# State-space scan: sums of log decays with the triangle stationary, four heads per product

## The chip, the cores and the metric

One core of a Trainium2 chip runs the whole kernel. The metric is device time in microseconds (us), the median over runs of the same program. The engines are TensorE (PE, whose weight loads are shown as PEld), VectorE (DVE), ScalarE (ACT) and GpSimd (POOL), each with its own queue of instructions; SyncE (SP) issues the transfers. They wait for each other at semaphores.

## The reference, cut to what matters

Four transformer-like layers run one after the other on 512 tokens; the change lies in the third one, a chunked state-space scan (Mamba-2 form): 32 heads of 64 channels in 4 groups, 4 chunks of 128 tokens. For each chunk and head it needs the sums of the log decay between two tokens, masked to the lower triangle, and their exponentials:

```python
def segsum(a):
    t = a.shape[-1]
    ar = jnp.broadcast_to(a[..., :, None], a.shape + (t,))
    ar = jnp.where(jnp.tril(jnp.ones((t, t), dtype=bool), -1), ar, 0.0)
    cs = jnp.cumsum(ar, axis=-2)
    return jnp.where(jnp.tril(jnp.ones((t, t), dtype=bool), 0), cs, -jnp.inf)
...
    lmat = jnp.exp(segsum(a)).astype(dt_)
    cb = jnp.einsum("bclgn,bcsgn->bgcls", cm, bm)
    y_diag = jnp.einsum("bgrcls,bcsgrp->bclgrp", cb[:, :, None] * lmat, x)
```

## The kernel before, in words

All matrices of weights are used as a pair of fp32r tiles, a rounded one (w_hi) and what it lacks (w_lo), so that each product of activations and weights is three fp32r passes: lines 985 to 987 (512 columns at a time) and 976 to 978 (256 columns) in this stage. For every half of a weight slot ACT makes w_hi (line 1903), then POOL makes w_lo (line 728, and 849 elsewhere), then PE may use it.

The scan runs over 16 units u, chunk i of group g with u = 4g + i, in 18 steps; the dense products of the stage (x, B, C and z of all groups, and the first part of the output) are cut in pieces and dealt out between the parts of the scan by a table (SCAN_FILL, scan_parts). Six half slots of them come ahead of the scan (PROLOGUE). In step s each engine has its own fixed order:

- PE: segments(s), pieces, carried(s-1) and within(s-1), pieces, chunk_products(s) (line 999), own_state(s-1), turn_back(s-2), pieces.
- POOL: weigh_x(s) (lines 753, 755), w_lo of the halves that ended in the first part of the step (low_half), place_decays(s+1) (line 738), decay_x(s) (line 763), w_lo of the halves that ended later.
- ACT: the exponentials of the segments (line 1743), SiLU of z (line 1720), w_hi, norms.
- DVE: convolutions, mask_products and weights(s) (line 2308), add_y(s-1) (lines 2318 to 2323), carry_state, y_low, gate (line 2347), scale_y (line 2355).

The sums are made by PE. log_decay holds the log decay of all tokens and heads. For a unit, place_decays(u) multiplies, for each of the two halves q of its eight heads, the strict triangle `after` with the log decays of four heads, into root[q]; one POOL instruction per half. segments(u) then makes eight fp32 products, each with one head's 128x128 matrix as the stationary operand and the triangle `upto` streaming 128 wide; four of them fill a bank, and ACT takes its exponential. A half waits for its own POOL signal (seg_in). Each of these products leaves two records in the trace, 16 per unit. Sums over whole chunks come once before the scan from line 1061, and the first use of POOL for the decays waits for dt_step, which DVE raises.

Of the kernel before, what the change touches and what calls it, by code (L numbers as in the profile page):

```python
# [18 lines left out]
ALU = mybir.AluOpType  # L19
ACT = mybir.ActivationFunctionType  # L20
AX_X = mybir.AxisListType.X
F32 = mybir.dt.float32
F32R = mybir.dt.float32r

P = 128
S = 512
NT = S // P
# [10 lines left out]
MH = 32  # L38
MG = 4
# [81 lines left out]
N_CONSTS = 20  # L121
# [19 lines left out]
def build(nc, t, out, sublayers=8):  # L141

    with ExitStack() as ctx:
# [30 lines left out]
        after = place("after", [P, P])  # L174
# [4 lines left out]
        cols = place("cols", [P, NSTACK * P])  # L179
        mod = place("mod", [P, 96])  # L180
# [10 lines left out]
        sq = [place(f"sq{j}", [P, S]) for j in range(2)]  # L191
        root = [place(f"root{j}", [P, S]) for j in range(2)]
# [86 lines left out]
        y_carried = place("y_carried", [P, S], offset=dist_off)  # L279

# [195 lines left out]
        PROLOGUE = 6  # L476
# [240 lines left out]
        def scan_pool(pool):  # L717
# [13 lines left out]
            def place_decays(u):  # L731

                g, i = divmod(u, NT)
                for q in range(2):
                    if u >= 1:
                        pool.wait_ge(seg_summed, 2 * (u - 1) + q + 1)
                    h0 = HPG * g + 4 * q
                    pool.tensor_tensor(root[q][:].rearrange("p (j l) -> p j l", l=P),
                                       after[:].unsqueeze(1).to_broadcast([P, 4, P]),
                                       log_decay[:, i, h0:h0 + 4].unsqueeze(2).to_broadcast([P, 4, P]), ALU.mult  # L740
                                       ).then_inc(seg_in, 1)
# [24 lines left out]
            pool.wait_ge(dt_step, 3)  # L766
# [17 lines left out]
        def _(pool):  # L784
# [18 lines left out]
            then(pool.memset(after[:], 1.0))  # L803
# [4 lines left out]
            then(pool.affine_select(out=after[:], in_=after[:], compare_op=ALU.is_gt, fill=0.0, base=0,  # L808
# [123 lines left out]
        def ssm_pe(pe, take, freed, one_cm, slot_cm, h_chunk, follows):  # L932
# [68 lines left out]
            def segments(u):  # L1001

                for q in range(2):
                    pe.wait_ge(seg_in, 2 * u + q + 1)
                    take(4 + q, seg_exp, 2 * u + q + 1)
                    for j in range(4):
                        ins = pe.matmul(bank[4 + q][:, P * j:P * j + P], root[q][:, P * j:P * j + P], upto[:],  # L1007
                                        start=True, stop=True)
                    ins.then_inc(seg_summed, 1)
# [42 lines left out]
            for d in range(PROLOGUE):  # L1052
                for f in range(8):
                    piece(d, f)
                    if d == 0 and f == 2:
                        turn_dt()
                if d == 2:
                    pe.wait_ge(dt_step, 3)
                    take(5, decay_ready, 1)
                    for j, tri in enumerate((upto, after, ones)):  # L1060
                        ins = pe.matmul(bank[5][:, P * j:P * j + P], tri[:], log_decay[:].rearrange("p i h -> p (i h)"),
                                        start=True, stop=True)
                    ins.then_inc(decay_sums, 1)
# [617 lines left out]
        def ssm_act(act, round_half):  # L1681
# [32 lines left out]
            def gate_silu(d):  # L1714

                kind, g, r, c = dense(d)
                j, m = divmod(r, 2)
                act.wait_ge(w_used, 2 * (n0 + 1 + d // 2) + m + 1)
                at = S * g + SLOT_W * j
                act.activation(z_tok[:, 2 * m:2 * m + 2, at:at + SLOT_W], bank[d % 3][:].rearrange("p (i w) -> p i w", i=2),  # L1720
                               ACT.Silu).then_inc(z_ready, 1)
# [528 lines left out]
        def ssm_dve(dve, link):  # L2250
# [12 lines left out]
                                     op0=ALU.mult, op1=ALU.mult).then_inc(dt_step, 1)  # L2263

# [103 lines left out]
            convolve_ended(range(PROLOGUE))  # L2368
# [576 lines left out]
```

## Time and profile before

| | us |
|---|---|
| median of 3 runs | 2839.55 |
| lowest, highest | 2838.43, 2848.16 |
| span of the profiled execution | 2849.3 |
| PE busy in the profiled execution | 2693.0 |
| VectorE, ScalarE, GpSimd busy | 1150.2, 1076.1, 1236.4 |
| granted clock of PE, mean | 0.962 |

The profiled execution is known by its span alone, from its first to its last instruction; no separate time is given for it. Its span is 9.7 us over the median and 1.1 us over the highest of the runs. PE is the engine to look at: it is busy for 95% of the span, and an instruction on another engine matters where PE's next one waits for it. "Busy" counts overlapping records, so the time that a product takes in a queue of them is read from start to start. The scan lies from about 1460 to 1792 us of the span.

### The profile page before, as it was taken

The numbers are of one execution on the slowest core, as the hardware profiler recorded it, in microseconds if no ns is written. First come the engines' busy times: TensorE is split into PE (matmuls) and PEld (weight loads), VectorE is DVE, ScalarE is ACT, GpSimd is POOL, SyncE is SP. The second block draws the span as 40 slices with busy tenths as digits, with TensorE's granted clock in tenths as the row PEclk, the third lists the DMA queues.
The fourth block names the chain that finished last, engine by engine and source line by source line (L and its number), as shares of the span: only waits on it lengthen the run. The fifth ranks groups of instructions, "written<-read, shape, count | busy, mean of one in ns | idle before, by whom it ended". The sixth has DMA issues, their size and how long they took to land.

```text
span 2849.3 us, 34441 instructions
## 1 busy us (share of the span) xinstructions
PE 2693.0 (95%) x13145; PEld 2149.3 (75%) x13145; DVE 1150.2 (40%) x1788; ACT 1076.1 (38%) x1728; POOL 1236.4 (43%) x652
## 2 busy tenths in 40 slices
PE   6997899999999899999999999999999997999998
PEld 5775567888876578888788888888888763788886
DVE  3168743222127632221236656233321488433312
ACT  3333543332237633332345555333322333433321
POOL 2322533444424334444345655444444485444442
PEclk8998989999999899999999999999999998999998
DMA  8654502223321013323221211223323110232321
GB/s 274 212 168 142 177 30 85 93 88 100 102 79 45 31 61 108 97 88 107 78 74 60 74 50 56 89 92 100 103 87 102 63 59 30 69 109 88 99 96 56
DMA packets 275967, 265.16 MB, mean 93 GB/s; under 512 B 20268, under 2 KB 274829, under 8 KB 275853
## 3 DMA queue, kind: packets, MB, share of 16 engines
q1 hardware_dynamic: 275853, 263.59, 29.2%
q8 instruction: 78, 1.28, 0.2%
q14 instruction: 36, 0.29, 0.0%
HBM read 261.47 MB, written 2.10 MB: 93 GB/s over the span
## 4 chain that ended last, share of the span: by engine, by line
PE 81%; DVE 11%; ACT 3%; issue 2%; SPq 1%; POOL 0%; DMA 0%; DVEq 0%; ACTq 0%
PE bank L1253 20%; PE bank L1255 20%; PE bank L1254 20%; DVE bank L2402 3%; PE bank L985 1%; PE bank L1277 1%; PE bank L987 1%; PE bank L986 1%; PE bank L1279 1%; PE bank L1278 1%; PE bank L1007 1%; PE bank L976 1%; PE bank L977 1%; PE bank L978 1%; PE bank L1357 1%
## 5 line engine op out<-in xcount | busy, mean ns | idle before, releaser
L849 POOL TENSOR_TENSOR w_lo<-w_raw,w_hi 128x1024 fp32r<-128x1024 f32 (+1 forms) x364 | 864.0, 2384 | 1276.0 <-ACT w_hi L1903 739.3
L1253 PE MATMUL bank<-h_hi,w_hi 128*128 128x512 f32 x1632 | 644.1, 395 | 19.1 <-DVE h_lo L2558 12.4
L1254 PE MATMUL bank<-h_lo,w_hi 128*128 128x512 f32 x1632 | 639.8, 392 | 0.0
L1255 PE MATMUL bank<-h_hi,w_lo 128*128 128x512 f32 x1632 | 639.4, 392 | 0.0
L1903 ACT ACTIVATE w_hi<-w_raw 128x1024 fp32r<-128x1024 f32 (+1 forms) x232 | 233.7, 1021 | 481.7 <-PE bank L1255 436.9
L1253 PEld LDWEIGHTS bank<-h_hi,w_hi 128*128 128x128 f32 x1632 | 309.6, 190 | 88.7 <-issue 19.7
L1254 PEld LDWEIGHTS bank<-h_lo,w_hi 128*128 128x128 f32 x1632 | 309.5, 190 | 65.8 <-issue 1.7
L1255 PEld LDWEIGHTS bank<-h_hi,w_lo 128*128 128x128 f32 x1632 | 309.3, 190 | 65.4
L1253 PE MATMUL bank<-a_hi,w_hi 128*128 128x512 f32 x704 | 273.9, 389 | 0.0
L1254 PE MATMUL bank<-a_lo,w_hi 128*128 128x512 f32 x704 | 273.9, 389 | 0.0
L1255 PE MATMUL bank<-a_hi,w_lo 128*128 128x512 f32 x704 | 273.9, 389 | 0.0
L2648 DVE TENSOR_TENSOR tmp<-sq,bank 128x512 f32<-128x512 f32 x88 | 60.6, 688 | 513.4 <-PE bank L1255 513.4
L2097 ACT ACTIVATE w_hi<-w_raw 128x1024 fp32r<-128x1024 f32 x176 | 183.2, 1055 | 170.7 <-PE bank L1255 170.7
L2652 DVE TENSOR_TENSOR a_lo<-tmp,a_hi 128x512 f32 x88 | 171.4, 1967 | 7.0 <-ACT a_hi L2112 7.0
L728 POOL TENSOR_TENSOR w_lo<-w_raw,w_hi 128x1024 fp32r<-128x1024 f32 x38 | 90.9, 2398 | 153.7 <-ACT w_hi L1903 153.7
L1254 PEld LDWEIGHTS bank<-a_lo,w_hi 128*128 128x128 f32 x704 | 132.1, 188 | 27.7
L1255 PEld LDWEIGHTS bank<-a_hi,w_lo 128*128 128x128 f32 x704 | 132.1, 188 | 27.4
L1253 PEld LDWEIGHTS bank<-a_hi,w_hi 128*128 128x128 f32 x704 | 132.1, 188 | 27.3
L2107 ACT ACTIVATE sq<-bank 128x512 f32<-128x512 f32 x44 | 26.4, 599 | 186.1 <-DVE tmp L2648 185.9
L2402 DVE SCALAR_TENSOR_TENSOR bank<-u_pad,cols,bank 128x512 f32<-128x512 f32 x125 | 94.5, 756 | 4.5
L2666 DVE TENSOR_TENSOR x_cm<-bank,x_cm 128x512 f32<-128x512 f32 x16 | 11.1, 692 | 197.6 <-PE bank L1255 197.6
L2668 DVE SCALAR_TENSOR_TENSOR x_cm<-bank,mod,x_cm 128x512 f32<-128x512 f32 x16 | 12.0, 751 | 195.2 <-PE bank L1255 195.2
(385 smaller groups left out, 4392.5 us busy)
## 6 DMA issues: line engine op xcount, KB each, us to landing
ada_w<-in_ada_w_dram SPq DMA_DIRECT2D x96, 512.0 KB, 6.1
w_raw<-in_ffn_gate_dram SPq DMA_DIRECT2D x22, 1024.0 KB, 5.3
w_raw<-in_ffn_up_dram SPq DMA_DIRECT2D x22, 1024.0 KB, 5.3
w_raw<-in_ffn_w_gate_dram SPq DMA_DIRECT2D x22, 1024.0 KB, 5.3
w_raw<-in_ffn_w_up_dram SPq DMA_DIRECT2D x22, 1024.0 KB, 5.2
w_raw<-in_ffn_down_dram SPq DMA_DIRECT2D x16, 1024.0 KB, 5.1
w_raw<-in_ssm_w_in_dram SPq DMA_DIRECT2D x16, 1024.0 KB, 5.3
w_raw<-in_ffn_w_down_dram SPq DMA_DIRECT2D x16, 1024.0 KB, 5.1
```

The costliest lines, as they stand in the source:

```text
L728: pool.tensor_tensor(w_lo[n % 2][:, :, half], w_raw[n % 2][:, :, half], w_hi[n % 2][:, :, half].bitcast(F32), ALU.subtract).then_inc(w_spl ...
L849: pool.tensor_tensor(w_lo[parity][:, 0:nk, half], w_raw[parity][:, 0:nk, half], w_hi[parity][:, 0:nk, half].bitcast(F32), ALU.subtract).th ...
L976: pe.matmul(out_, a_hi_, b_hi_, start=k == 0, stop=False)
L977: pe.matmul(out_, a_lo_, b_hi_, start=False, stop=False)
L1253: pe.matmul(dst[m][:], hi, src_hi(k0 + k), start=first and k == 0, stop=False)
L1254: pe.matmul(dst[m][:], hi, src_lo(k0 + k), start=False, stop=False)
L1255: ins = pe.matmul(dst[m][:], lo, src_hi(k0 + k), start=False, stop=last and k == nk - 1)
L1903: act.activation(w_hi[n % 2][:, 0:nk, half], w_raw[n % 2][:, 0:nk, half], ACT.Copy).then_inc(w_rounded, 1)
L2097: act.activation(w_hi[par][:, :, half], w_raw[par][:, :, half], ACT.Copy).then_inc(w_rounded, 1)
L2402: link(dve.scalar_tensor_tensor(out=acc[:] if k < k1 - 1 else v, in0=u_pad[:, c, k:k + S], scalar=tap(k), in1=acc[:], op0=ALU.mult, op1=AL ...
L2648: dve.tensor_tensor(tmp[q][:], sq[q][:], bank[2 + q][:], ALU.mult).then_inc(gated, 1)
L2652: dve.tensor_tensor(a_lo[:, bass.ds(i * 2 + q, 1), :], tmp[q][:].unsqueeze(1), hi, ALU.subtract).then_inc(a_ready, 1)
```

## The change

- DVE rounds log_decay into a new fp32r tile log_hi (a copy of 128x128) and, once the products over whole chunks have read log_decay (decay_sums), puts log_decay minus log_hi back into log_decay, between the third and the fourth convolution of the prologue.
- place_decays multiplies the triangle `upto` with log_hi and with the rest: two POOL instructions per half instead of one, four per unit. They write fp32r tiles: place_hi where root lay, and the low ones in a part of z_tok that is not yet written (units 0 to 12) or in spent buffers of B (units 13 to 15). One signal is raised per half, after its second instruction. POOL's first one now waits for dt_step 5.
- segments makes two fp32r products per half, 512 wide, with the constant triangle `after` as the stationary operand, four heads streaming; the second adds the low part to the first in the bank. Four products per unit instead of eight.
- The new homes of tiles bring waits: POOL at units 0 and 13, ACT ahead of the first SiLU of z of the last group.
- `after` is an fp32r tile, made from `ones` without its own memset, log_hi lies over mod and its neighbours, which are not used any more by then.

```diff
-        after = place("after", [P, P])
+        after = place("after", [P, P], F32R)
...
+        log_hi = place("log_hi", [P, NT, MH], F32R, offset=mod_off)
+        place_hi = [place(f"place_hi{j}", [P, S], F32R, offset=root_off + j * S * 4) for j in range(2)]
+        z_low = [in_big(f"z_low{j}", [P, S], 8 * j + 6, F32R) for j in range(2)]
+        b_low = [in_big(f"b_low{j}", [P, S], 64 + 4 * j, F32R) for j in range(2)]
+        LOW_IN_Z = NT * (MG - 1) + 1
...
                 for q in range(2):
                     if u >= 1:
                         pool.wait_ge(seg_summed, 2 * (u - 1) + q + 1)
+                    elif q == 0:
+                        pool.wait_ge(dt_turned, 1)
+                    if u == LOW_IN_Z and q == 0:
+                        pool.wait_ge(st_summed, 3 * (MG - 1))
+                        pool.wait_ge(cb_summed, NT * (MG - 1))
                     h0 = HPG * g + 4 * q
-                    pool.tensor_tensor(root[q][:].rearrange("p (j l) -> p j l", l=P),
-                                       after[:].unsqueeze(1).to_broadcast([P, 4, P]),
-                                       log_decay[:, i, h0:h0 + 4].unsqueeze(2).to_broadcast([P, 4, P]), ALU.mult
-                                       ).then_inc(seg_in, 1)
+                    for part, logs in ((place_hi[q], log_hi[:].bitcast(F32)), (place_low(u, q), log_decay[:])):
+                        ins = pool.tensor_tensor(part[:].rearrange("p (j l) -> p j l", l=P),
+                                                 upto[:].unsqueeze(1).to_broadcast([P, 4, P]),
+                                                 logs[:, i, h0:h0 + 4].unsqueeze(2).to_broadcast([P, 4, P]), ALU.mult)
+                    ins.then_inc(seg_in, 1)
...
-            pool.wait_ge(dt_step, 3)
+            pool.wait_ge(dt_step, 5)
             place_decays(0)
...
-                    for j in range(4):
-                        ins = pe.matmul(bank[4 + q][:, P * j:P * j + P], root[q][:, P * j:P * j + P], upto[:],
-                                        start=True, stop=True)
-                    ins.then_inc(seg_summed, 1)
+                    pe.matmul(bank[4 + q][:], after[:], place_hi[q][:], start=True, stop=False)
+                    pe.matmul(bank[4 + q][:], after[:], place_low(u, q)[:], start=False, stop=True).then_inc(seg_summed, 1)
...
+                if g == MG - 1 and j == 0 and m == 0:
+                    act.wait_ge(seg_summed, 2 * LOW_IN_Z)
...
+            dve.wait_ge(dt_step, 3)
+            dve.tensor_copy(log_hi[:], log_decay[:]).then_inc(dt_step, 1)
...
-            convolve_ended(range(PROLOGUE))
+            convolve_ended(range(3))
+            dve.wait_ge(dt_step, 4)
+            dve.wait_ge(decay_sums, 1)
+            dve.tensor_tensor(log_decay[:], log_decay[:], log_hi[:].bitcast(F32), ALU.subtract).then_inc(dt_step, 1)
+            convolve_ended(range(3, PROLOGUE))
```

On POOL, ahead of unit 5 (step 4 of the scan), the order before is this: w_lo of a z half, the two instructions of place_decays(5), then decay_x(4) and the next w_lo.

```order
L728 TENSOR_TENSOR w_lo_56<-w_raw_52,w_hi_54 128x8x128
L738 TENSOR_TENSOR root_80<-after,log_decay 128x512
L738 TENSOR_TENSOR root_81<-after,log_decay 128x512
L763 TENSOR_TENSOR xdec<-xdt_174,decay 128x512
L728 TENSOR_TENSOR w_lo_56<-w_raw_52,w_hi_54 128x8x128
L753 TENSOR_TENSOR xdt_175<-xs_tok,dt_tok 128x512
```

After the change the same place reads as follows (place_decays stands at line 755, low_half at 739):

```order
L739 TENSOR_TENSOR w_lo_56<-w_raw_52,w_hi_54 128x8x128
L755 TENSOR_TENSOR place_hi_188<-upto,log_hi 128x512
L755 TENSOR_TENSOR z_low_190<-upto,log_decay 128x512
L755 TENSOR_TENSOR place_hi_189<-upto,log_hi 128x512
L755 TENSOR_TENSOR z_low_191<-upto,log_decay 128x512
L780 TENSOR_TENSOR xdec<-xdt_174,decay 128x512
L739 TENSOR_TENSOR w_lo_56<-w_raw_52,w_hi_54 128x8x128
```

Two instructions have become four, in the same place; what stands behind them has moved back by two.

On PE, around segments(2), the order before has dense pieces of 512 columns on both sides of the eight fp32 products:

```order
L985 MATMUL bank<-h_hi,w_hi_55 128x512
L986 MATMUL bank<-h_lo,w_hi_55 128x512
L987 MATMUL bank<-h_hi,w_lo_57 128x512
L1007 MATMUL bank<-upto,root_80 128x128 x4
L1007 MATMUL bank<-upto,root_81 128x128 x4
L985 MATMUL bank<-h_hi,w_hi_55 128x512
L986 MATMUL bank<-h_lo,w_hi_55 128x512
```

After the change (dense pieces at lines 1001 to 1003, segments at 1022 and 1023):

```order
L1001 MATMUL bank<-h_hi,w_hi_55 128x512
L1002 MATMUL bank<-h_lo,w_hi_55 128x512
L1003 MATMUL bank<-h_hi,w_lo_57 128x512
L1022 MATMUL bank<-place_hi_188,after 128x512
L1023 MATMUL bank<-z_low_190,after 128x512
L1022 MATMUL bank<-place_hi_189,after 128x512
L1023 MATMUL bank<-z_low_191,after 128x512
L1001 MATMUL bank<-h_hi,w_hi_55 128x512
```

Eight products with operands of 128 columns have become four with 512 columns; nothing else in PE's order moved.

## Rows read from the trace of the kernel before

**Rows 1.** The page: the chain that ended last, shares by engine
```profile
PE 81%; DVE 11%; ACT 3%; issue 2%; SPq 1%; POOL 0%; DMA 0%; DVEq 0%; ACTq 0%
```

**Rows 2.** Groups by line, 1455 to 1790: busy us, mean ns | idle before
```profile
L738 POOL TENSOR_TENSOR root<-after,log_decay 128x512 f32<-128x512 f32 x32 | 38.5, 1222 | 0.0
L1007 PE MATMUL bank<-upto,root 128*128 128x128 f32 x256 | 36.8, 303 | 12.4 <-POOL root L738 10.8 <-DVE state L2339 1.4 <-DVE state L2337 0.2
```

**Rows 3.** Chain in order of time, 1430 to 1810: start us, us, what
```profile
1524.23 1.78 PE bank L1007 x16
...
1733.62 1.78 PE bank L1007 x16
```

**Rows 4.** Timeline of TensorE around unit 3: start us, us, what [idle before]
```profile
1523.39 0.39 PE L985 MATMUL bank<-h_hi,w_hi 128*128 128x512 f32 x1
...
1524.07 1.95 PE L1007 MATMUL bank<-upto,root 128*128 128x128 f32 x16
1525.77 0.47 PE L985 MATMUL bank<-h_hi,w_hi 128*128 128x512 f32 x1
1526.09 0.39 PE L986 MATMUL bank<-h_lo,w_hi 128*128 128x512 f32 x1
```

**Rows 5.** Timeline of GpSimd (POOL) ahead of units 0, 1, 2, 5, 6
```profile
1460.23 2.04 POOL L738 TENSOR_TENSOR root<-after,log_decay 128x512 f32<-128x512 f32 x2
...
1481.89 2.04 POOL L738 TENSOR_TENSOR root<-after,log_decay 128x512 f32<-128x512 f32 x2
...
1501.07 2.94 POOL L738 TENSOR_TENSOR root<-after,log_decay 128x512 f32<-128x512 f32 x2
...
1563.96 2.37 POOL L728 TENSOR_TENSOR w_lo<-w_raw,w_hi 128x1024 fp32r<-128x1024 f32 x1 [13.09 <-ACT w_hi L1903]
1566.29 2.04 POOL L738 TENSOR_TENSOR root<-after,log_decay 128x512 f32<-128x512 f32 x2
...
1585.50 2.94 POOL L738 TENSOR_TENSOR root<-after,log_decay 128x512 f32<-128x512 f32 x2
```

**Rows 6.** Timeline of TensorE at units 0, 1, 2, 5
```profile
1461.32 3.78 PE L1007 MATMUL bank<-upto,root 128*128 128x128 f32 x16 [4.14 <-POOL root L738]
...
1482.98 3.35 PE L1007 MATMUL bank<-upto,root 128*128 128x128 f32 x16 [2.21 <-POOL root L738]
...
1503.86 2.02 PE L1007 MATMUL bank<-upto,root 128*128 128x128 f32 x16 [0.23 <-DVE state L2337]
...
1567.38 2.69 PE L1007 MATMUL bank<-upto,root 128*128 128x128 f32 x16 [2.21 <-POOL root L738]
```

**Rows 7.** Timeline of VectorE between the convolutions before the scan
```profile
1432.95 0.81 DVE L2281 TENSOR_SCALAR tmp<-bank,cols 128x512 f32<-128x512 f32 x1 [1.40 <-PE bank L987]
...
1445.48 0.81 DVE L2281 TENSOR_SCALAR tmp<-bank,cols 128x512 f32<-128x512 f32 x1 [3.42 <-PE bank L951]
```

**Rows 8.** By stretch: us, busy PE PEld DVE ACT POOL, granted clock PEclk
```profile
1565.40:1568.80 3.40, 1.42 (x11) 1.39 (x12) 1.50 (x2) 3.12 (x5) 3.40 (x4) 1.00 0.00 0
1568.80:1572.20 3.40, 3.40 (x18) 3.40 (x17) 0.00 (x0) 2.25 (x3) 3.40 (x3) 0.50 0.02 5
...
1605.40:1608.80 3.40, 3.40 (x18) 2.83 (x17) 3.37 (x5) 3.10 (x7) 2.22 (x2) 1.00 0.64 227
```

**Rows 9.** Timelines of VectorE and TensorE where VectorE ends the wait
```profile
1560.86 1.29 DVE L2308 TENSOR_TENSOR sq<-sq,cb_mask 128x512 f32<-128x512 f32 x2
...
1583.53 4.01 DVE L2308 TENSOR_TENSOR seg_e<-seg_e,cb_mask 128x512 f32<-128x512 f32 x2
...
1592.16 2.53 DVE L2347 TENSOR_TENSOR xs_tok<-xs_tok,z_tok 128x512 f32<-128x512 f32 x1
...
1603.58 0.46 PE L999 MATMUL bank<-c_cm,b_cm 128*128 128x128 f32 x2 [0.88 <-DVE xs_tok L2323]
...
1759.58 0.46 PE L999 MATMUL bank<-c_cm,b_cm 128*128 128x128 f32 x2 [1.48 <-DVE xs_tok L2323]
...
1764.80 2.17 PE L1007 MATMUL bank<-upto,root 128*128 128x128 f32 x16 [1.39 <-DVE state L2339]
```

More of the change, by code:

```diff
@@ L120 @@
 ADA_PLACES = ada_places()
-N_CONSTS = 20
+N_CONSTS = 19
 AHEAD = 2
@@ L179, in build @@
         cols = place("cols", [P, NSTACK * P])
+        mod_off = base[0]
         mod = place("mod", [P, 96])
@@ L191, in build @@
         sq = [place(f"sq{j}", [P, S]) for j in range(2)]
+        root_off = base[0]
         root = [place(f"root{j}", [P, S]) for j in range(2)]
@@ L279, in build, with place_low @@
         y_carried = place("y_carried", [P, S], offset=dist_off)
+        log_hi = place("log_hi", [P, NT, MH], F32R, offset=mod_off)
[3 more added lines that the diff above has]
+        LOW_IN_Z = NT * (MG - 1) + 1
+        def place_low(u, q):
+            return (z_low if u < LOW_IN_Z else b_low)[q]
         y_out = in_big("y_out", [P, NT, D], 0)
@@ L802, in _ @@
             then(pool.memset(upto[:], 1.0))
-            then(pool.memset(after[:], 1.0))
             then(pool.iota(dist[:], pattern=[[-1, S]], base=S - P, channel_multiplier=1, allow_small_or_imprecise_dtypes=True))
@@ L807, in _ @@
                                     pattern=[[1, P]], channel_multiplier=-1))
-            then(pool.affine_select(out=after[:], in_=after[:], compare_op=ALU.is_gt, fill=0.0, base=0,
+            then(pool.affine_select(out=after[:], in_=ones[:], compare_op=ALU.is_gt, fill=0.0, base=0,
                                     pattern=[[-1, P]], channel_multiplier=1))
@@ L1059, in ssm_pe @@
                     take(5, decay_ready, 1)
-                    for j, tri in enumerate((upto, after, ones)):
-                        ins = pe.matmul(bank[5][:, P * j:P * j + P], tri[:], log_decay[:].rearrange("p i h -> p (i h)"),
+                    for j, tri in enumerate((upto[:], after[:].bitcast(F32), ones[:])):
+                        ins = pe.matmul(bank[5][:, P * j:P * j + P], tri, log_decay[:].rearrange("p i h -> p (i h)"),
                                         start=True, stop=True)
```

## The prediction

> **What bounds the kernel now.** I read the page's chain of waits first: PE carries 81% of it and POOL less than half a per cent [rows 1]. A microsecond taken off PE is therefore worth a microsecond wherever PE works without a pause, and nothing where its next instruction waits for another engine. So the second view is the table of groups in the scan alone, where the sums stand: 256 records at line 1007 with 36.8 us busy, and idle time in front of them, 10.8 us of which POOL ended and 1.6 us DVE [rows 2]. The sums thus have two faces, work on PE and a wait for POOL. The third view is the chain in order of time, to see at which of the 16 units it is the one and at which the other. At seven units (3, 4, 7, 8, 11, 12, 13) the chain passes through line 1007 with no other engine in front; the first and the last of the seven cost 1.78 us each [rows 3]. At four (0, 1, 5, 9) PE stood idle until POOL ended; of these I show 0, 1 and 5, and 9 repeats 5 with the same idle time of 2.21 us [rows 6]. At unit 2 POOL and DVE end within a few tenths of each other [rows 5, 6]. At 6, 10, 14 and 15 DVE ends the next wait on PE, before or after the sums [rows 9].
>
> **What PE gains.** A run of dense pieces, fp32r with 512 columns, starts every (1524.07 - 1523.39) / 3 = 0.227 us. The old sums of unit 3 hold PE from 1524.07 to 1525.77, and the piece behind them takes 0.32 us to the next start instead of 0.227, so they cost 1.70 + 0.09 = 1.79 us [rows 4]. The four new products have the form of those dense pieces (a 128x128 stationary fp32r tile, 512 fp32r columns) and stand between them, so I price them at 4 x 0.227 = 0.91 us. The gain is 0.88 us a unit; over seven units 6.2 us. Its bounds: 0 if a product needs two passes (4 x 0.45 = 1.8), 0.88 if one. I take one, the row of the same form. At units 6, 10, 14 and 15 I count none: the chunk product behind the sums (line 999) waits 0.88 us at unit 6 and 1.48 us at 14 for DVE's add_y, and at 15 the sums themselves wait 1.39 us for DVE's state [rows 9]. What PE saves there becomes waiting. Unit 10 is like 6.
>
> **What POOL adds.** Two instructions more per unit, of the same shape as the old pair. The pair took 2.04 us where nothing disturbed it, 2.94 us where DVE did [rows 5]; the mean of one is 1.22 us [rows 2]. That is 32 more instructions, 33 to 39 us of POOL, and POOL has the room; the question is who waits. The signal of a half now comes after two instructions, that of the second half after four. At the seven free units the work is done well ahead and hidden behind PE's pieces; were that cover gone, 2.04 us would be lost at each.
>
> At the waiting units, PE can end the sums only when the fourth instruction is done and two last products have run: start of the pair + 4.08 + 0.05 for the signal + 0.45 us at full clock or 0.9 us at half. The old end is PE's start plus its duration.
> - Unit 0: old 1461.32 + 3.78 = 1465.10; new 1460.23 + 4.13 + 0.45 to 0.9 = 1464.81 to 1465.26. Nothing lost: the old sums ran at half clock and were as slow as the new preparation.
> - Unit 1: old 1486.33; new 1486.47 to 1486.92. Loss 0.35 us.
> - Unit 2: here the pair takes 2.94, so new 1501.07 + 2.94 + 2.04 + 0.05 + 0.45 to 0.9 = 1506.55 to 1507.0 against 1505.88. Loss 0.9 us.
> - Units 5 and 9: old 1570.07; new 1570.87 to 1571.32. Loss 1.0 us each.
> - Units 6 and 10: the pair at 1585.50 took 2.94, and PE would end some 0.7 us later, but DVE's wait of 0.88 us behind it covers that. Nothing, 0.7 us each if the cover goes.
> - Unit 15: POOL's later work is shifted into DVE's way by up to half of one added instruction, 0 to 0.5; I take 0.2 us.
>
> Sum of the losses (durations and starts of rows 5 and 6): 0.35 + 0.9 + 2.0 + 0.2 = 3.4 us, from 2.1 to 5.5.
>
> **What the clock adds.** Behind the wait at unit 5 the granted clock is 0.50 for 3.4 us (1.2 instead of 2.4 GHz), while PE is busy throughout [rows 8]. PE had been idle for 2.21 us before. Where it was idle for 0.88 us (1603.58), the following 3.4 us are at full clock [rows 8, 9]. The new wait at such a unit is longer and in two parts: about 3.2 us (2.21 + 1.02), a first half of the sums, and another 1.1 to 1.6 us. Two things follow. More of the low stretch falls into waiting: at unit 5 the end of the sums moves from 1570.07 to about 1571.1 of a stretch that ends at 1572.2, which gives back (2.1 - 1.1) / 2 = 0.5 us; three units like this, 1.0 us with less at the first. And a second low stretch may follow, which costs 3.4 / 2 = 1.7 us; at units 0, 1, 5 and 9 that is 0 to 6.8 us, and 1.7 us more if unit 2 gets one. The trace has no wait of this shape. Its nearest rows are the 2.21 us, followed by one low stretch, and the 0.88 us, followed by none; the second part lies between them, so I take half, 3.4 us.
>
> **The small edits.** DVE's copy to log_hi falls ahead of a pause of 1.40 us and the subtraction ahead of one of 3.42 us [rows 7]; neither delays a convolution, and at worst the copy waits for a POOL instruction of 2.37 us [rows 5], of which about 1 us would show at the second convolution and be gone before PE needs it. POOL's wait for dt_step 5 is met with the subtraction, at least 14 us ahead of unit 0 (before the convolution at 1445.48, against 1460.23). In POOL's queue weigh_x, decay_x and w_lo are behind it. The waits at unit 13 and ACT's before z are implied by orders that hold already: the products they name stand ahead in PE's own queue, so w_hi and the exponentials behind ACT's wait are not held up. The memset that goes at the start is a fraction of a microsecond ahead of PE's first product. All nothing.
>
> **The sum.** -6.2 + 3.4 - 1.0 + 3.4 = -0.4 us. In the profiled execution 2849.3 becomes 2848.9; that span is 9.7 us above the median of the runs, so I carry the difference over: 2839.55 - 0.4 = 2839.1 us. The bounds: -6.2 + 2.1 - 1.5 + 0 = -5.6 gives 2834, and -6.2 + 5.5 + 6.8 + 1.7 = +7.8 gives 2847.
>
> **Rivals.**
> - *The whole PE saving arrives.* If POOL's second pair ran ahead everywhere, 16 x 0.88 = 14.1 us would go, 2825. For it: PE is 81% of the chain [rows 1]. Against it: the four waits [rows 2, 6], and DVE behind four more units [rows 9].
> - *POOL in DVE's way.* DVE's two multiplications at line 2308 take 1.29 us when POOL is idle and 4.01 us when w_lo and the pair run beside them; the gate takes 2.53 us in the same stretch [rows 9]. The excess, 2.7 us for two, is about the rest of a POOL instruction each. DVE sets PE's pace from unit 5 to 6, 9 to 10 and 13 to 15. If the added POOL instructions catch two more of DVE's there and in unit 2, at 1.02 us each, four stretches cost 8.2 us, 2847, slower than before. It decides against the change as soon as one more per two stretches is caught. Against it: the instructions of POOL that follow are only shifted, so some collisions go as others come. The Trainium skill (SBUF — State Buffer, "SBUF: two separate sides") states that POOL and a DVE operation with two SBUF inputs share a port pair under an exclusive lock, and the loser blocks for the whole instruction; the 4.01 us agree with that, and by this rule the longer DVE times above would follow.
> - *The clock stays low.* If at the four waiting units and at 2, 6 and 10 two further low stretches follow, seven places lose 2 x 1.7 us, 23.8 instead of 3.4: 2859, slower. It decides from the third extra stretch on, since the sum then turns positive. For it: the wait at these units is now in two parts. Against it: after 2.21 us idle the clock was back after one stretch [rows 8].
> - *The new products are not one pass.* Then the 6.2 us are not there: 2839.1 + 6.2 = 2845. Against it: the rows of the same form [rows 4].
>
> **How the numbers follow.** Forecast 0.62; the whole saving 0.08; DVE collisions 0.15; clock 0.08; two passes 0.07. The range runs from 2831 to 2849: it takes in the forecast's bounds, the DVE and the two-pass case, with 2 to 3 us at either side for the spread of the runs, and leaves out the whole saving and the clock case, 0.16. A measurement of this kernel tells about 0.5% (14 us) from no change. Only the first rival reaches that to the fast side, and barely: 0.06. Only the clock case, or it together with the collisions, reaches it to the slow side: 0.07. Within: 0.87.
>
> **What would show it.** In the trace after: products of 512 columns at lines 1022 and 1023 starting 0.227 us apart and holding PE for 0.9 us at units 3, 4, 7, 8, 11 to 13; about 3.2 us of idle time ahead of them at units 1, 5 and 9 and a second pause between the halves; a pause between the halves at unit 2; PEclk at 0.50 behind each, for one stretch or for two. Wrong I would be if the pauses are not there, if the sums at the free units wait for POOL too, if line 2308 or 2347 grows in the mean by more than half a microsecond, or if the time of line 999's waits for DVE grows by more than the PE time saved.

## The result: slower by 0.4%

| | before | after |
|---|---|---|
| median, us (18 runs each) | 2841.91 | 2857.07 |
| lowest, highest | 2838.43, 2852.08 | 2849.18, 2865.35 |
| ratio after : before | | 1.0037, 95% interval 1.0026 to 1.0049 |
| span of the profiled execution | 2849.3 | 2855.2 |
| the scan in it | 335.5 | 348.0 |

The time lies outside the range of the prediction, on its slow side; the difference of 0.37%, 10.5 us (7.4 to 13.9), is within the 0.5% that were called no change. The two medians lie 15.2 us apart; the ratio with its interval is what all kernels here are compared by. "The scan" is from the end of PE's last work ahead of unit 0's sums, or from their first product where PE does not wait for it, to its first product of the output's remainder. It grew by 12.5 us. The spans differ by 5.9 us only, mainly because the stretches of granted clock 0.50 outside the scan add up to 200.5 us in the one execution and 190.5 us in the other, worth 5 us at half speed; they vary from one execution to the next for every kernel here, and the scan is therefore compared by itself.

The page of after, busy us (share of the span) and instructions of each engine, and the shares of its chain of waits:

```profile
PE 2681.2 (94%) x12953; PEld 2131.7 (75%) x12953; DVE 1158.9 (41%) x1790; ACT 1074.9 (38%) x1728; POOL 1272.8 (45%) x683
...
PE 15%; DVE 1%; POOL 0%; ACT 0%; issue 0%; DVEq 0%
```

PE has 11.8 us less to do and POOL 36.4 us more, and still the span is longer. The chain breaks off in the last layer here, so nothing in it answers to [rows 1, 3].

The products came out as priced. On TensorE, after, around unit 3 (start us, us, what), against [rows 4]:

```profile
1526.35 0.39 PE L1003 MATMUL bank<-h_hi,w_lo 128*128 128x512 f32 x1
1526.57 0.40 PE L1022 MATMUL bank<-place_hi,after 128*128 128x512 f32 x1
1526.81 0.39 PE L1023 MATMUL bank<-z_low,after 128*128 128x512 f32 x1
1527.04 0.40 PE L1022 MATMUL bank<-place_hi,after 128*128 128x512 f32 x1
1527.27 0.39 PE L1023 MATMUL bank<-z_low,after 128*128 128x512 f32 x1
1527.50 0.39 PE L1001 MATMUL bank<-h_hi,w_hi 128*128 128x512 f32 x1
```

Four products hold PE from 1526.57 to 1527.50, 0.93 us instead of 1.79. What went wrong is in the idle time. The groups of the scan after, 1450 to 1798 (busy us, mean ns | idle before and what ended it), against [rows 2]:

```profile
L755 POOL TENSOR_TENSOR place_hi<-upto,log_hi 128x512 fp32r<-128x512 f32 x32 | 39.5, 1234 | 0.0
L755 POOL TENSOR_TENSOR z_low<-upto,log_decay 128x512 fp32r<-128x512 f32 x26 | 29.7, 1144 | 0.0
L2326 DVE TENSOR_TENSOR seg_e<-seg_e,cb_mask 128x512 f32<-128x512 f32 x16 | 25.8, 1650 | 0.8
L1022 PE MATMUL bank<-place_hi,after 128*128 128x512 f32 x32 | 16.6, 518 | 30.6 <-POOL z_low L755 23.6 <-DVE state L2357 5.1 <-DVE g_lo L2381 1.9
L1015 PE MATMUL bank<-c_cm,b_cm 128*128 128x128 f32 x32 | 6.3, 279 | 2.5 <-DVE xs_tok L2341 2.5
```

And VectorE's multiplications before, 1440 to 1800:

```profile
L2308 DVE TENSOR_TENSOR seg_e<-seg_e,cb_mask 128x512 f32<-128x512 f32 x16 | 19.3, 1249 | 0.8
```

PE now waits 30.6 us in front of the sums, instead of 12.4: for POOL 23.6 instead of 10.8, for DVE 7.0 instead of 1.6. The saving on PE was turned into waiting, and more.

**By unit.** The stretch of a unit u runs from the chunk product of u-1 to that of u (line 1015, 999 before); that of unit 0 begins with the scan. Sums over the units named, us, for both kernels and the experiments below (E3 stands for the run e3_light_free, and so on). Every column is one profiled execution of its kernel; the last row adds up the stretches of granted clock 0.50 in that scan, which differ between executions too:

| units | before | after | E1 | E2 | E3 | E4 | E5 | E6 | E7 | E8 | E9 |
|---|---|---|---|---|---|---|---|---|---|---|---|
| 0 | 18.9 | 20.5 | 18.5 | 19.5 | 19.6 | 18.5 | 18.5 | 20.5 | 18.2 | 12.7 | 12.3 |
| 1, 5, 9 | 67.6 | 75.1 | 63.2 | 74.0 | 73.4 | 65.1 | 68.1 | 52.7 | 55.2 | 52.7 | 55.2 |
| 2 | 19.7 | 22.1 | 18.8 | 21.0 | 20.6 | 18.8 | 22.2 | 19.3 | 19.7 | 19.3 | 19.7 |
| 3, 13 | 36.8 | 35.1 | 35.2 | 36.8 | 35.5 | 35.9 | 35.1 | 35.3 | 36.8 | 35.2 | 36.8 |
| 4, 8, 12 | 60.9 | 63.5 | 58.5 | 64.1 | 58.5 | 64.0 | 63.3 | 58.5 | 60.9 | 58.5 | 60.9 |
| 7, 11 | 42.2 | 42.4 | 40.5 | 42.1 | 40.5 | 42.4 | 42.3 | 40.5 | 42.2 | 40.5 | 42.2 |
| 6, 10, 14 | 56.4 | 55.8 | 56.3 | 56.7 | 55.8 | 55.8 | 55.9 | 54.4 | 54.3 | 54.4 | 54.4 |
| 15 and rest | 33.1 | 33.5 | 32.7 | 34.0 | 34.2 | 34.2 | 34.6 | 34.2 | 33.1 | 33.6 | 33.1 |
| scan | 335.5 | 348.0 | 323.8 | 348.1 | 338.1 | 334.7 | 340.1 | 315.3 | 320.4 | 306.9 | 314.6 |
| clock 0.50 in it | 17.1 | 34.1 | 10.2 | 20.5 | 30.7 | 20.5 | 6.8 | 13.7 | 3.4 | 0 | 0 |

Units 0, 1, 2, 5 and 9 lost 11.5 us. Units 4, 8 and 12, three of the seven on which the whole gain rested, lost 2.7 us; 7 and 11 gained nothing; of the seven only 3 and 13 gained, 0.85 us each.

**A unit that was to gain.** VectorE after, around unit 4 (before, the two multiplications took 1.29 us at such a place: [rows 9]):

```profile
1543.03 3.03 DVE L2326 TENSOR_TENSOR seg_e<-seg_e,cb_mask 128x512 f32<-128x512 f32 x2
1545.98 0.68 DVE L2352 TENSOR_TENSOR state<-state,decay 128x512 f32<-128x512 f32 x1
1546.70 0.69 DVE L2357 TENSOR_TENSOR state<-state,bank 128x512 f32<-128x512 f32 x1
1547.30 1.12 DVE L2381 SCALAR_TENSOR_TENSOR g_lo<-bank,cols,g_hi 128x128 fp32r<-128x128 f32 x4
```

POOL beside it:

```profile
1538.07 1.49 POOL L755 TENSOR_TENSOR place_hi<-upto,log_hi 128x512 fp32r<-128x512 f32 x1
...
1541.52 1.04 POOL L755 TENSOR_TENSOR z_low<-upto,log_decay 128x512 fp32r<-128x512 f32 x1
1542.52 2.40 POOL L739 TENSOR_TENSOR w_lo<-w_raw,w_hi 128x1024 fp32r<-128x1024 f32 x1
```

And TensorE, with the idle time ahead in brackets:

```profile
1547.53 0.47 PE L1022 MATMUL bank<-place_hi,after 128*128 128x512 f32 x1 [0.61 <-DVE state L2357]
1547.84 0.40 PE L1023 MATMUL bank<-z_low,after 128*128 128x512 f32 x1
1548.57 0.47 PE L1022 MATMUL bank<-place_hi,after 128*128 128x512 f32 x1 [0.33 <-DVE g_lo L2381]
```

The sums of unit 4 do not wait for POOL. The two added instructions push the next w_lo back to 1542.52; it then runs until 1544.92, DVE's multiplications begin at 1543.03 and take 1.7 us longer, carry_state ends late, and PE waits for it. The same place before, on POOL:

```profile
1538.61 2.38 POOL L728 TENSOR_TENSOR w_lo<-w_raw,w_hi 128x1024 fp32r<-128x1024 f32 x1 [0.65 <-ACT w_hi L1903]
```

And on VectorE:

```profile
1541.38 1.29 DVE L2308 TENSOR_TENSOR seg_e<-seg_e,cb_mask 128x512 f32<-128x512 f32 x2
```

There w_lo ended at 1540.99, 0.4 us ahead of the multiplications. Units 8 and 12 have the pattern of 4 with waits of 1.12 and 1.09 us for state and 0.33 us for g_lo. At 7 the operation that is caught is the one behind, state times decay at line 2352, 1.52 us beside POOL's decays instead of 0.68, and PE waits 0.28 us for g_lo.

**A unit that waited.** TensorE after, at unit 5 (before: one wait of 2.21 us, [rows 6]):

```profile
1570.59 0.50 PE L1022 MATMUL bank<-place_hi,after 128*128 128x512 f32 x1 [3.21 <-POOL z_low L755]
1570.92 0.44 PE L1023 MATMUL bank<-z_low,after 128*128 128x512 f32 x1
1572.77 0.80 PE L1022 MATMUL bank<-place_hi,after 128*128 128x512 f32 x1 [1.40 <-POOL z_low L755]
1573.36 0.63 PE L1023 MATMUL bank<-z_low,after 128*128 128x512 f32 x1
1573.78 0.42 PE L992 MATMUL bank<-w_hi,h_hi 128*128 128x256 f32 x1
```

The stretches behind it (us, busy PE PEld DVE ACT POOL, then the granted clock), against [rows 8]:

```profile
1571.10:1574.50 3.40, 2.00 (x7) 1.55 (x7) 0.00 (x0) 1.07 (x2) 3.40 (x4) 0.51 0.00 0
1574.50:1578.00 3.50, 3.50 (x18) 3.50 (x18) 0.00 (x0) 1.41 (x2) 3.42 (x3) 0.51 0.15 32
1578.00:1581.40 3.40, 3.40 (x31) 3.40 (x30) 0.00 (x0) 0.60 (x1) 0.18 (x1) 1.00 1.01 275
```

Unit 5 lost 2.49 us in two parts. POOL's first decay instruction starts at 1568.50, and the last product of the sums ends at 1573.36 + 0.63 = 1573.99, 5.49 us later; before, it was 1570.07 - 1566.29 = 3.78. That is 1.71 us. Then the clock is 1.2 GHz until 1578.0, 4.0 us behind the sums; before it was 2.1 us. The difference at half speed is an estimated 0.95 us. Together that is 2.66 us, a little more than was lost, as the ends of products in a trace are modelled. Units 1 and 9 likewise have 6.8 us of low clock each instead of 3.4.

### The profile page after: what moved, and what is told of

Same layout as the page of the kernel before. It is cut to its first block and busy times, and to the rows that moved or that the text cites. A ratio compares the mean times of both kernels' runs of the same rounds, so it can differ in the third digit from the quotient of the medians.

```text
span 2855.2 us, 34094 instructions
## 1 busy us (share of the span) xinstructions
PE 2681.2 (94%) x12953; PEld 2131.7 (75%) x12953; DVE 1158.9 (41%) x1790; ACT 1074.9 (38%) x1728; POOL 1272.8 (45%) x683
## 3 DMA queue, kind: packets, MB, share of 16 engines
q8 instruction: 76, 1.25, 0.2%
## 5 line engine op out<-in xcount | busy, mean ns | idle before, releaser
L1267 PE MATMUL bank<-h_hi,w_hi 128*128 128x512 f32 x1632 | 642.8, 394 | 19.1 <-DVE h_lo L2580 12.4
L1267 PEld LDWEIGHTS bank<-h_hi,w_hi 128*128 128x128 f32 x1632 | 309.0, 189 | 88.6 <-issue 19.5
```

The lines of the kernel that those rows point to most:

```text
L1267: pe.matmul(dst[m][:], hi, src_hi(k0 + k), start=first and k == 0, stop=False)
```

## The experiments

E1 and E2 each do one half of the change, E3 and E4 take the added POOL work away at one set of units each, E5 takes the idle time of PE away but not the wait, and E6 to E9 take the cause of the waits away. In E1, E3 and E4 the low part of the decays is left out at the units concerned; the second product reads the high part again, so that PE's work stays. The number of runs of a kernel is given with its time where an interval is.

### The saving without POOL's work, and POOL's work without the saving

E1, after with `light` at all 16 units:

```diff
-                    for part, logs in ((place_hi[q], log_hi[:].bitcast(F32)), (place_low(u, q), log_decay[:])):
+                    light = u in range(16)
+                    for part, logs in ((place_hi[q], log_hi[:].bitcast(F32)), (place_low(u, q), log_decay[:]))[:1 if light else 2]:
...
-                    pe.matmul(bank[4 + q][:], after[:], place_low(u, q)[:], start=False, stop=True).then_inc(seg_summed, 1)
+                    light = u in range(16)
+                    pe.matmul(bank[4 + q][:], after[:], (place_hi[q] if light else place_low(u, q))[:], start=False, stop=True).then_inc(seg_summed, 1)
```

> The changed kernel with GpSimd's work of before: the low tiles are left out, both products of a half read the rounded tile, so TensorE has exactly the four products of the change and GpSimd two instructions per unit. Theory 1 (the loss is GpSimd's two added instructions, which end the sums later at units 0, 1, 2, 5, 9 and push w_lo into VectorE's multiplications at 4, 7, 8, 11, 12): the gain of 0.9 us comes at the seven free units, the long waits are those of before, and the scan (335.5 us before, 348.0 after, from the idle time ahead of unit 0 to the first piece of the output product) takes 327 to 331 us; time 0.15 to 0.3% under before. Theory 2 (a TensorE that comes sooner only waits for VectorE's state and g_lo, whatever GpSimd does): the free units keep their 21.0 to 21.1 us, the scan takes 333 to 336 us, time as before.

E2, before with each half's instruction issued twice, the first into the place of the low part (with the waits of the change that this place needs):

```diff
-                    pool.tensor_tensor(root[q][:].rearrange("p (j l) -> p j l", l=P),
-                                       after[:].unsqueeze(1).to_broadcast([P, 4, P]),
-                                       log_decay[:, i, h0:h0 + 4].unsqueeze(2).to_broadcast([P, 4, P]), ALU.mult
-                                       ).then_inc(seg_in, 1)
+                    for part in (place_low(u, q), root[q]):
+                        ins = pool.tensor_tensor(part[:].rearrange("p (j l) -> p j l", l=P),
+                                                 after[:].unsqueeze(1).to_broadcast([P, 4, P]),
+                                                 log_decay[:, i, h0:h0 + 4].unsqueeze(2).to_broadcast([P, 4, P]), ALU.mult)
+                    ins.then_inc(seg_in, 1)
```

> The kernel before with GpSimd's added work alone: each half of place_decays is made twice, once into the place of the low tile (not read) and once into root; TensorE keeps its eight fp32 products. Theory 1: the loss is there without the gain, and larger than in the changed kernel by what TensorE gained at units 3, 6, 10 and 13 and in part elsewhere: scan 350 to 357 us, time 0.5 to 0.8% over before; line 2308 in the mean over 1.3 us; second low stretches of the clock at units 1, 5, 9. Theory 2: only the later signals at units 1, 2, 5, 9 show, 1 us each: scan 338 to 342 us.

E1: ratio to before 0.9973 (0.9957 to 0.9989, 10 runs), scan 323.8 us, 11.7 less than before and under the 327 to 331 expected. Of the 11.7 us, 5.6 stand at the seven free units, near the 6.2 of the forecast, and 4.0 at units 5 and 9, which have no low stretch in this execution. E2: 1.0054 (1.0032 to 1.0075, 6 runs), scan 348.1 us, 12.6 more, where 350 to 357 were expected; a second low stretch came at unit 5 alone, not at 1 and 9. Its waits in front of the sums:

```profile
L1018 PE MATMUL bank<-upto,root 128*128 128x128 f32 x256 | 40.0, 311 | 23.9 <-POOL root L749 19.6 <-DVE state L2352 4.1
```

So POOL's added work makes the loss by itself, with the old products too: PE waits 19.6 us for POOL instead of 10.8. But the two halves of the change do not add up: -11.7 and +12.6 would give +0.9, and together they give +12.5. The 32 added instructions cost 12.6 us with the old products and 24.2 with the new ones; the new products save 11.7 us without that work and 0.1 with it. Against E2, after is 2.3 us faster at units 3, 4, 8, 12 and 13, and 3.2 us slower at 0, 1, 2, 5 and 9. There PE is done sooner with the first half and waits longer for the second (1.26 us instead of 0.84 at units 1 and 2), and the clock is low for 34.1 us of the scan instead of 20.5. How much of this low clock comes from the longer wait, and how much differs between executions anyway, is not shown.

### Which units pay for it

E3 and E4 have the edit of E1, with other units:

```diff
+                    light = u in (4, 7, 8, 11, 12)
```

> The changed kernel, but at units 4, 7, 8, 11 and 12 the low tiles are left out (GpSimd makes one tile per half, both products read it): there, and only there, GpSimd's work is that of before. Theory 1 (w_lo, pushed back by the two added instructions, meets VectorE's multiplications and holds back state and g_lo, for which TensorE waits): these units fall from 21.6, 21.2, 22.1, 21.2 and 19.9 us to 20.2 to 20.3, unit 12 to 18.2, the others stay; scan 348 to 341 us. Theory 2 (TensorE's sooner arrival alone makes those waits): they stay within 0.3 us, scan 347 to 348.

```diff
+                    light = u in (0, 1, 2, 5, 9)
```

> The changed kernel, but the low tiles are left out at units 0, 1, 2, 5 and 9, where the sums wait for GpSimd. Theory 1: these units take what they take with the light preparation everywhere, 18.5, 21.8, 18.8, 20.7 and 20.7 us, instead of 20.5, 24.8, 22.1, 25.2 and 25.1; the five others with losses keep them; scan 348 to 331 us. Were the losses at these units only the later signals without the clock, they would fall by 1 to 2 us each and the scan to 340.

Each is one execution, read by its scan. E3: 338.1 us, 9.9 under after. Units 4, 7, 8, 11 and 12 take 20.15, 20.24, 20.16, 20.26 and 18.20 us as expected, 6.9 us less in all than after; half of the other 3 us is unit 2 (20.6), where the low stretch of the clock is missing in this execution, so the scan came out under the 341 expected. E4: 334.7 us, 13.3 under after, 3.7 over the expectation; units 0, 1 and 2 come as expected, units 5 and 9 take 21.7 us, not 20.7: they have a low stretch of 3.4 us, which E1 lacks there. The units where PE waits for POOL thus pay 13 to 15 us (the five are 15.2 us shorter in E4, others 1.9 us longer) and the seemingly free ones 7 to 10; the two differences of the scans, 23.2 us, are about the 24.2 us between after and E1. VectorE in E3 at unit 4:

```profile
1535.46 1.59 DVE L2328 TENSOR_TENSOR seg_e<-seg_e,cb_mask 128x512 f32<-128x512 f32 x2
```

And the w_lo of POOL that ran into it in after:

```profile
1533.51 2.39 POOL L739 TENSOR_TENSOR w_lo<-w_raw,w_hi 128x1024 fp32r<-128x1024 f32 x1
```

With the two instructions gone w_lo overlaps the multiplications for 0.4 us instead of 1.9, and they take 1.59 us instead of 3.03. PE does not wait there.

### How much of it is the clock

E5, after with products whose results are overwritten, ahead of the waits of four units:

```diff
                 for q in range(2):
-                    pe.wait_ge(seg_in, 2 * u + q + 1)
                     take(4 + q, seg_exp, 2 * u + q + 1)
+                    if u in (0, 1, 5, 9):
+                        for _ in range(4 if q else 22 if u == 0 else 13):
+                            pe.matmul(bank[4 + q][:], after[:], h_hi[:, 0, :], start=True, stop=True)
+                    pe.wait_ge(seg_in, 2 * u + q + 1)
```

> The changed kernel with extra products (512 columns, result overwritten) on TensorE while it would idle ahead of the two halves of the sums at units 0, 1, 5 and 9: 22, 13, 13, 13 ahead of the first half, 4 ahead of the second. The waits for GpSimd stay as long as they are. Theory 1 (part of the loss is the low clock behind the waits): no stretch at 1.2 GHz behind these units, and units 0, 1, 5 and 9 fall by 2 to 3 us each, to about 18, 22, 22.5 and 22.5; scan 348 to 336 to 340 us, time 0.3 to 0.4% under the changed kernel. Theory 2 (idle time only, the clock costs little): 346 to 348 us.

Ratio to before 1.0011 (0.9999 to 1.0022, 10 runs), scan 340.1 us, 7.9 under after and at the upper edge of what theory 1 gave. TensorE at unit 5:

```profile
1565.80 3.14 PE L1023 MATMUL bank<-h_hi,after 128*128 128x512 f32 x13
1569.20 0.50 PE L1025 MATMUL bank<-place_hi,after 128*128 128x512 f32 x1 [0.27 <-POOL z_low L755]
1569.54 0.39 PE L1026 MATMUL bank<-z_low,after 128*128 128x512 f32 x1
1569.77 1.09 PE L1023 MATMUL bank<-h_hi,after 128*128 128x512 f32 x4
1571.38 0.50 PE L1025 MATMUL bank<-place_hi,after 128*128 128x512 f32 x1 [0.52 <-POOL z_low L755]
```

The stretches there, granted clock as above:

```profile
1568.80:1572.20 3.40, 2.61 (x12) 1.78 (x12) 0.63 (x1) 0.98 (x3) 3.40 (x4) 1.00 0.00 0
1572.20:1575.60 3.40, 3.40 (x31) 3.40 (x30) 0.00 (x0) 2.42 (x3) 3.40 (x3) 1.00 0.02 5
```

PE still waits for POOL's last instruction, but it is not idle, the clock stays at 2.4 GHz, and units 1, 5 and 9 are 2.2 to 2.5 us shorter each, unit 0 2.0. The second half starts as late as it did, 10.56 us into unit 5 against 10.52, so the gain there lies behind the wait. The low clock therefore costs some 9 us at these four units after. Before paid for it too: E7, below, takes idle time and low stretch away at units 1, 5 and 9 and gains 4.1 us at each, 2.2 of them the wait; the rest is about what 3.4 us at half speed cost (1.7), though no run takes it apart. Unit 2, which got no such products, kept its low stretch of 3.4 us. The dip at these units thus goes with PE's idling and not with the form of the new products; E8, below, has them and no dip.

### What makes PE wait at all

POOL after, ahead of unit 5 (before: 13.09 us idle, [rows 5]):

```profile
1566.17 2.38 POOL L739 TENSOR_TENSOR w_lo<-w_raw,w_hi 128x1024 fp32r<-128x1024 f32 x1 [13.98 <-ACT w_hi L1919]
1568.50 1.04 POOL L755 TENSOR_TENSOR place_hi<-upto,log_hi 128x512 fp32r<-128x512 f32 x1
```

POOL has been idle for 13.98 us when it begins. place_decays(5) needs nothing of what it waits for: it stands in POOL's queue behind a w_lo that waits for ACT's w_hi. E6 is after and E7 before with the two in the other order:

```diff
-                for d in ends[0]:
-                    low_half(d)
                 if s + 1 < U_SCAN:
                     place_decays(s + 1)
+                for d in ends[0]:
+                    low_half(d)
```

> The changed kernel with one thing swapped in GpSimd's order: place_decays(s+1) stands ahead of the w_lo of the halves that end in the first part of the step, instead of behind it. Theory 1: at units 1, 5 and 9 the preparation no longer waits for a z half, the idle time of 3.2 and 1.3 us and the low stretches go, and these units take 20 to 21 us instead of 24.8 to 25.2; unit 2 falls too; scan 328 to 336 us, time 0.2% under before to the same. Theory 2: w_lo, now later by four instructions, takes the place of the wait in front of TensorE's dense pieces, scan 343 us or more.

> The kernel before with the same swap: place_decays(s+1) ahead of the w_lo of the step's first part. Theory 1: units 1, 5 and 9 lose their 2.2 us of idle time and the low stretch behind it, about 3 us each, scan 324 to 329 us, time 0.2 to 0.4% under before. Theory 2: w_lo comes 2 us later and its waits replace the others, scan 334 us or more.

E6: 0.9940 (0.9919 to 0.9960, 6 runs), scan 315.3 us. E7: 0.9952 (0.9935 to 0.9968, 8 runs), scan 320.4 us. Both gained more than theory 1 gave (328 to 336 and 324 to 329). POOL of E6 ahead of unit 5:

```profile
1548.49 1.04 POOL L755 TENSOR_TENSOR place_hi<-upto,log_hi 128x512 fp32r<-128x512 f32 x1
...
1551.67 1.04 POOL L755 TENSOR_TENSOR z_low<-upto,log_decay 128x512 fp32r<-128x512 f32 x1
1560.75 2.42 POOL L739 TENSOR_TENSOR w_lo<-w_raw,w_hi 128x1024 fp32r<-128x1024 f32 x1 [8.05 <-ACT w_hi L1919]
```

All four decay instructions are done 8 us before w_lo can start, and what was 13.98 us of idling is 8.05. Units 1, 5 and 9 fall from 75.1 to 52.7 us after and from 67.6 to 55.2 before. With the order mended the change gains in the scan: 315.3 against 320.4 us. In the time of the whole kernel the two intervals overlap. The new order also mends units 4, 8 and 12, to the 58.5 us that E1 and E3 have without the added work, though POOL's work is complete here: w_lo, no longer held up by the decays, ends before the multiplications. VectorE of E6 at unit 4:

```profile
1539.03 1.29 DVE L2326 TENSOR_TENSOR seg_e<-seg_e,cb_mask 128x512 f32<-128x512 f32 x2
```

1.29 us as before. In both kernels unit 0 remains, whose decays stand behind the last w_lo of the prologue. E8 (after) and E9 (before) move them ahead of it as well, on top of E6 and E7:

```diff
-            pool.wait_ge(dt_step, 5)
-            place_decays(0)
+            if first:
+                pool.wait_ge(dt_step, 5)
+                place_decays(0)
+                return
...
                 for m in range(2):
+                    if isinstance(n, int) and n == SLOT["ssm"] + 2 + PROLOGUE // 2 and m == 1:
+                        scan_pool(pool, True)
```

> The changed kernel with place_decays(s+1) ahead of the step's w_lo (as in the run before with that swap), and place_decays(0) ahead of the last w_lo half of the prologue. Theory 1: the idle time of 5.1 and 0.8 us at unit 0 and the low stretch behind go too, unit 0 falls from 20.5 to 14 to 16 us, scan 308 to 312 us, time 0.6 to 0.8% under the kernel before. Theory 2: the dense pieces then wait for that w_lo half, unit 0 stays over 18 us and the scan at 313 to 316.

> The kernel before with both moves of GpSimd's work: place_decays(s+1) ahead of the w_lo of the first part of the step, and place_decays(0) ahead of the last w_lo of the prologue. The sums stay as they were, eight fp32 products and two GpSimd instructions a unit. It tells how much of the fast version belongs to the order of GpSimd and how much to the products. Theory 1 (with GpSimd's preparation out of PE's way PE's saving of some 0.88 us a unit arrives at nearly all units): unit 0 falls from 18.2 us of the order alone to 13 to 14.5, the rest stays as it is there, the scan takes 314 to 317 us, that is 7 to 10 us more than with the new sums (306.9), and the time lies 0.65 to 0.8% under that of before. Theory 2 (the products are worth nothing here, everything is in the order): scan 307 to 309 us, the time 0.9% under that of before.

E8: 0.9910 (0.9893 to 0.9927, 5 runs), scan 306.9 us; E9: 0.9940 (0.9923 to 0.9956, 4 runs), scan 314.6 us. The scan of E8 is a little under the 308 to 312 expected, that of E9 inside its 314 to 317. E8 is the fastest kernel here, 0.9% under before; its scan has no stretch of low clock, and neither has that of E9. The new products are worth 7.7 us between these two scans: 8.2 at units 1, 3, 4, 5, 7, 8, 9, 11, 12 and 13, 0.65 to 0.86 at each, and 0.4 at unit 2; 6, 10 and 14 give nothing, and 0 and 15 give 0.9 us back. What PE still waits for in E8 is in its groups:

```profile
L1026 PE MATMUL bank<-place_hi,after 128*128 128x512 f32 x32 | 13.5, 422 | 4.3 <-DVE state L2361 2.2 <-DVE g_lo L2385 1.0 <-POOL z_low L755 0.9
```

4.3 us in front of the sums, where after had 30.6, and of POOL 0.9 instead of 23.6.

## Why the prediction was wrong, point by point

- **The products: right.** 0.23 us apart, 0.93 us a unit instead of 1.79; the two-pass rival is out. Units 3 and 13 gained 0.85 us each, against 0.88 forecast. That 6, 10 and 14 give nothing held in E8 against E9 as well.
- **The seven free units: the step that failed.** The prediction had POOL's added work "hidden behind PE's pieces", with 2.04 us lost at each "were that cover gone": the sums themselves were covered, at no free unit do they wait for POOL. But I asked only who waits for place_decays, and not for what stands behind it on POOL. There w_lo moves back into DVE's multiplications, and DVE is late for PE. -6.2 us forecast, with 0 as the worst; measured +1.2 (0.85 x 2 gained, 2.7 lost at 4, 8 and 12, 0.2 at 7 and 11). Its bounds held only the doubt about the passes. E1 shows what was forecast here, 5.6 us gained, once POOL's two added instructions are gone.
- **POOL in DVE's way: the right rival in the wrong place.** It named the stretches in which DVE already sets the pace (2, 5 to 6, 9 to 10, 13 to 15), where the change lost little by it, and left out those in which DVE was just early enough: at unit 4 w_lo had ended 0.4 us ahead. E6, which keeps all of POOL's work and only moves it, shows that it is the overlap and not the amount. The Trainium skill (SBUF — State Buffer, "SBUF: two separate sides") gives an exclusive lock on a shared port pair, held for the whole instruction; the trace agrees at unit 4, where the two multiplications end at 1546.06, that is 1.14 us after POOL's w_lo, and take 1.29 us when undisturbed; in E3 they end 1.15 us after it.
- **POOL's losses at the waiting units: too small.** Start to end at unit 5 grew by 1.71 us; the forecast was 1.0, of which 0.5 was to come back by the clock. The third instruction took 1.22 us, so the four ended after 4.21 us instead of 4.08, and the last two products, at half clock, took 1.22 us from start to end instead of 0.45 to 0.9. Nothing lost at 6 and 10 was right: PE waits 1.26 us for the second half there, and they still gained 0.3 us each.
- **The clock: in its bounds, the value too low.** I took half of 0 to 6.8 us and gave 1.0 back. All of units 0, 1, 5 and 9 have the second low stretch, and unit 2 got its own of 3.4 us, which stood in the bounds with 1.7. At unit 5 the net of the two terms was 0.95 us (4.0 us of low clock behind the sums instead of 2.1), where I had 1.7 / 2 - 0.5 = 0.35; at unit 1 it was 2.0 (4.6 us, from 1484.61 to 1489.2, instead of 0.6). Units 0, 1, 2, 5 and 9 lost 11.5 us in all, with POOL's part, instead of 0.35 + 0.9 + 2.0 - 1.0 + 3.4 = 5.65. The rival in which the clock stays low at 6 and 10 too is out: they have no low stretch.
- **The small edits: right.** DVE's copy and subtraction show, and the convolutions are where they were. VectorE after, against [rows 7]:

```profile
1424.37 0.23 DVE L2281 CAST log_hi<-log_decay 128x128 fp32r<-128x128 f32 x1
...
1437.81 0.28 DVE L2389 TENSOR_TENSOR log_decay<-log_decay,log_hi 128x128 f32<-128x128 f32 x1
1441.31 0.81 DVE L2299 TENSOR_SCALAR tmp<-bank,cols 128x512 f32<-128x512 f32 x1 [3.22 <-PE bank L967]
```

  The subtraction ends inside a pause of 3.4 us, and 3.22 of it are left.
- **The sum.** Forecast -0.4 us. The free units missed by 7.4, the waiting ones by 5.9; 6, 10, 14 and 15 came out 0.4 better than counted (-0.2 against +0.2): -0.4 + 7.4 + 5.9 - 0.4 = 12.5, the growth of the scan. The upper end of POOL's losses, 5.5 us, does not follow from its terms: with 0.7 us each at 6 and 10 they add up to 6.3, which would have moved the upper bound from 2847 to 2848, still below the result.
- **The signs of being wrong: none came.** The pauses and the low stretches were where the prediction put them, no free unit waited for POOL, line 2308 grew by 0.23 us in the mean over both of its tiles (seg_e alone 1.25 to 1.65 us), line 2347 fell, and line 999's waits for DVE fell from 3.4 to 2.5 us. The loss stood in a row that was not on the list: the waits for DVE in front of the sums, 7.0 us instead of 1.6. The mean hid that three pairs of multiplications, at 4, 8 and 12, took 1.7 to 2.2 us longer.
- **What I read past.** [Rows 5] show POOL idle for 13.09 us in front of the w_lo that stands before the decays of unit 5. I read the row as the start of the decays and asked how much longer they would take, not why they start there. That wait was worth more than the products: mended alone (E7) it gives 15.1 us of scan, and with it mended the change has its gain.

What stays open: when the clock falls. At units 5 and 9 E1 and E4 run the same instructions behind the same 2.21 us of idle time; E4 has a low stretch of 3.4 us there and E1 none. At unit 14 PE waits 2.30 us for DVE ahead of the chunk product in after and in E3, E4, E6 and E8; 3.4 us of low clock follow in E3, E4 and E6, none in after and E8. So the length of the wait alone does not settle it, and my rule of half could not have been right but by luck. And the time of the whole kernel and the scan agree within the intervals for every kernel that has one (12.5 us and 10.5 us for the change), but no run fixes the clock outside the scan, so a difference of 2 or 3 us there can't be excluded.

## What to carry to other kernels

Where work is added to an engine with room, follow its queue behind the addition too: what is pushed back may run into another engine, although nobody waits for the added work itself. Where PE waits for an engine that was idle just before, look at what stands ahead in that engine's queue: an instruction that waits 13 us for a third engine holds up everything behind it, and another order there was worth more here than faster products. And a wait that grows costs more than its length if the clock falls behind it: price both from the same place.

## What the hardware showed that was not expected

- Behind the wait in two parts (3.2 and 1.2 to 1.4 us) the granted clock was 0.50 for 6.8 us at units 1, 5 and 9 after, where one wait of 2.21 us had 3.4 us behind it before. In E2 it was 3.4 us behind 3.21 and 0.84 us (unit 1) and behind 3.21 and 1.02 us (unit 9). At unit 2 waits of 0.43 and 1.26 us were followed by 3.4 us after, about the same waits also in E5, and by none in E3.
- At units 5 and 9 the same wait of 2.21 us was followed by 3.4 us of low clock in before and E4 and by none in E1, with 0.27 us of idle time between the halves.
- 13 products on PE in place of 3.2 us of idle time kept the clock at full speed at each of three units (E5).
- VectorE's pair of multiplications of a 128x512 tile at unit 4 went by where POOL's w_lo lay: it took 1.29 us with w_lo ended 0.4 us ahead (before and E6, which has all of POOL's added work), 1.59 us with 0.4 us of overlap (E3), 3.03 us with 1.9 us (after).
- On POOL the products of a triangle with decays took 1.04 us undisturbed with an fp32r result, like the old ones with an fp32 result (2.04 us for two, [rows 5]).
